# Recurrence of a two-layer RWKV-7/GLA trunk: operands in PSUM, small products moved between VectorE and GpSimd, and two Newton levels of the inverse without TensorE's identity products

### Which function is being tuned?

```python
def _wkv7_scan(r, w, k, kk, a, v, s0):
    def step(s, inp):
        r_t, w_t, k_t, kk_t, a_t, v_t = inp
        s_kk = jnp.einsum('zbhvk,zbhk->zbhv', s, kk_t)
        s = (s * w_t[..., None, :] - s_kk[..., :, None] * (kk_t * a_t)[..., None, :]
             + v_t[..., :, None] * k_t[..., None, :])
        return s, jnp.einsum('zbhvk,zbhk->zbhv', s, r_t)
...
# in _mixer_conv_wkv: decay and iclr from low-rank products, then
    k_mod = heads(kf[None] * (1.0 + (iclr - 1.0) * k_a))
    o, s_fin = _wkv7_scan(...)            # both directions z
    o = _unorient(o)
    gn = ((o - mu) * lax.rsqrt(var + GN_EPS)).reshape(b, t, WKV_W) * ln_w + ln_b
    bonus = jnp.sum(rh[None] * k_mod * r_k, axis=(0, -1))[..., None] * vh
    o_wkv = (gn + bonus.reshape(b, t, WKV_W)) * jax.nn.silu(zw.astype(f32))
```

### What does the change do?

- Y of levels 4 and 5 is summed by VectorE (2Y plus the bank) as in levels 1 to 3; the products with I22 and ScalarE's two copies are gone.
- The bonus's two one-column matmuls on the two parts of RKB become one of two columns; VectorE sums the pair in a reduce, and GpSimd adds the halves of the tokens once per round.
- The tanh of the gate is written back into its PSUM bank and read there by VectorE; the product of KK and exp(bk) is made by GpSimd (xb), and VectorE's b1 is gone.
- The factors FT and WLE are made by GpSimd in one tensor_tensor (and one copy in odd steps); the decayed state XS and the output OUT are made by VectorE, and the carried state lies in PSUM (DSP) behind the sums of CH1.
- pe_so is split in two, and the lists of the four engines are reordered. GpSimd's list of a step is now xb, ao, ro, km, ko, ff, pr, tk, nm.

The diff, cut to its core (further waits of the same kind are left out):

```diff
@@ -574,10 +573,9 @@
         tt(pool, ID2[:], IDB[:, 0:64], IDB[:, 64:128], ALU.add).then_inc(*pool.tick('id2'))
-        pool.h.tensor_copy(out=RKB[:, 0:8], in_=VEC[:, V_RK:V_RK + 8]).then_inc(*pool.tick('rk0'))
+        pool.h.tensor_copy(out=RKB[:, 0:16:2], in_=VEC[:, V_RK:V_RK + 8]).then_inc(*pool.tick('rk0'))
         pool.wait_ge('pool', 'rk0')
-        tt(pool, RKB[:, 8:16], VEC[:, V_RK:V_RK + 8], RKB[:, 0:8], ALU.subtract).then_inc(*pool.tick('rk'))
-        ts1(pool, I22[:], ID2[:], 2.0, ALU.mult).then_inc(*pool.tick('i22'))
+        tt(pool, RKB[:, 1:16:2], VEC[:, V_RK:V_RK + 8], RKB[:, 0:16:2], ALU.subtract).then_inc(*pool.tick('rk'))
...
@@ -724,7 +722,7 @@
     def pe_ta(pe, c, m):
-        claim(pe, GA, ('act', 'ta', c, m))
+        claim(pe, GA, ('dve', 'bo', c, m))
...
@@ -749,11 +747,10 @@
                 for q in range(2):
-                    o = 4 * a + 2 * q + p
-                    for k in range(2):
-                        for h in range(2):
-                            x = mm(pe, PS[GB][hs(h), o:o + 1], PRB[hs(h), 2 * a + p, q * 64:(q + 1) * 64],
-                                   RKB[hs(h), 8 * k + 2 * c + p:8 * k + 2 * c + p + 1], k == 0, k == 1)
+                    o = 2 * (4 * a + 2 * q + p)
+                    jj = 2 * (2 * c + p)
+                    for h in range(2):
+                        x = mm(pe, PS[GB][hs(h), o:o + 2], PRB[hs(h), 2 * a + p, q * 64:(q + 1) * 64], RKB[hs(h), jj:jj + 2], True, True)
...
@@ -806,13 +811,10 @@
         bank = INV[m % 2]
-        claim(pe, bank, ('dve' if k < 4 else 'act', 'y', c, m, k))
+        claim(pe, bank, ('dve', 'y', c, m, k))
         for s in range(8):
-            if k >= 4:
-                for h in range(2):
-                    mm(pe, PS[bank][hs(h), 64 * s:64 * s + 64], I22[hs(h), :], Y[m % 4][hs(h), s, :], True, False)
             for h in range(2):
-                x = mm(pe, PS[bank][hs(h), 64 * s:64 * s + 64], GI[m % 2][hs(h), s, :], Y[m % 4][hs(h), s, :], k < 4, True)
+                x = mm(pe, PS[bank][hs(h), 64 * s:64 * s + 64], GI[m % 2][hs(h), s, :], Y[m % 4][hs(h), s, :], True, True)
...
@@ -831,24 +834,28 @@
     def pe_u(pe, c, i):
-        pe.wait_ge('act', 'y', c, i // 2, 5)
+        pe.wait_ge('dve', 'y', c, i // 2, 5)
         claim(pe, CH0, ('act', 'uu', c, i))
         for u in range(4):
...
         x.then_inc(*pe.tick('uu', c, i))
-    def pe_so(pe, c, i):
+    def pe_sv(pe, c, i):
         m, e = i // 2, i % 2
-        claim(pe, CH0, ('act', 'ob', c, i) if i < 16 else ('dve', 'ob', c, i))
-        claim(pe, CH1, ('dve', 'dd', c, m) if e else ('dve', 'xp', c, m))
+        pe.wait_ge('act', 'uu', c, i)
         pe.wait_ge('act', 'bkt', c, i)
+        claim(pe, CH1, ('dve', 'xp', c, m) if e == 0 else ('dve', 'xs', c, m + 1) if m < 15 else ('dve', 'out', c, 7))
         for u, (z, p) in enumerate(UZ):
             for h in range(2):
...
                 x = mm(pe, PS[CH1][hs(h), u * 64:(u + 1) * 64], BKT[e][hs(h), u, 1, :], Vs[hs(h), chunk(z, i), p, :], False, True)
         x.then_inc(*pe.tick('ss', c, i))
+    def pe_oo(pe, c, i):
+        m, e = i // 2, i % 2
+        claim(pe, CH0, ('act', 'ob', c, i) if i < 16 else ('dve', 'ob', c, i))
...
@@ -871,11 +878,12 @@
         pe_u(pe, c, 2 * m) if S else None
+        pe_ny(pe, c, m + 1, 4) if B else None
         pe_th(pe, c, m + 5) if T else None
-        pe_ny(pe, c, m + 1, 4) if B else None
         pe_scb(pe, c, 2 * m + 7) if N else None
         pe_ny(pe, c, m + 2, 1) if A else None
-        pe_so(pe, c, 2 * m) if S else None
+        pe_sv(pe, c, 2 * m) if S else None
+        pe_oo(pe, c, 2 * m) if S else None
...
@@ -884,11 +892,12 @@
         pe_ny(pe, c, m + 2, 2) if A else None
-        pe_ta(pe, c, m + 5) if T else None
         pe_u(pe, c, 2 * m + 1) if S else None
         pe_n0(pe, c, m + 3) if N else None
         pe_g(pe, c, m + 2, 2) if A else None
-        pe_so(pe, c, 2 * m + 1) if S else None
+        pe_ta(pe, c, m + 5) if T else None
+        pe_sv(pe, c, 2 * m + 1) if S else None
+        pe_oo(pe, c, 2 * m + 1) if S else None
...
@@ -1015,12 +1026,9 @@
         act.wait_ge('pe', 'ta', c, m)
-        if m == 0:
-            act.wait_ge('pool', 'kkf', c, 7)
-        else:
-            act.wait_ge('dve', 'bo', c, m - 1)
-        act.h.activation(out=T512[1][:], in_=PS[GA][:], func=ACT.Tanh, scale=0.5).then_inc(*act.tick('ta', c, m))
+        act.h.activation(out=PS[GA][:], in_=PS[GA][:], func=ACT.Tanh, scale=0.5).then_inc(*act.tick('ta', c, m))
...
@@ -1075,21 +1083,18 @@
         act_th(act, c, m + 5) if T else None
-        act_ny(act, c, m + 1, 4) if B else None
         act_ob(act, c, 2 * m) if S and m < 8 else None
         act_g(act, c, m + 1, 4) if B else None
         act_g(act, c, m + 2, 1) if A else None
         act_z0(act, c, 2 * m + 1) if S else None
-        act_ny(act, c, m + 1, 5) if B else None
         act_uu(act, c, 2 * m + 1) if S else None
         act_ear(act, c, m + 5) if T else None
...
         act_ob(act, c, 2 * m + 1) if S and m < 8 else None
         act_ta(act, c, m + 5) if T else None
-        if B:
-            act_bkt(act, c, 2 * m + 2)
-            act_bkt(act, c, 2 * m + 3)
+        act_bkt(act, c, 2 * m + 2) if B else None
+        act_bkt(act, c, 2 * m + 3) if B else None
...
@@ -1181,62 +1188,35 @@
-    def dve_ff(dve, c, m):
-        dve.wait_ge('act', 'ebk', c, m)
-        dve.wait_ge('pool', 'ft0')
-        if m == 0 and c:
-            dve.wait_ge('pool', 'out', c - 1, 7)
-            dve.wait_ge('pool', 'xs', c - 1, 15)
-            dve.wait_ge('dve', 'sb', c - 1, 30)
-        a, b = 2 * pos_of(0, m), 2 * pos_of(1, m)
-        one = bass.AP(CF, C_ONE, [[NCF, 128], [0, 2]])
-        stt(dve, FT[:, 4 * m + 4:4 * m + 6], EAR[:, a:a + 2, 128], MSK[:, 4, 2 * m + 1:2 * m + 2], one, ALU.mult, ALU.mult).then_inc(*dve.tick('ff0', c, m))
-        stt(dve, FT[:, 4 * m + 2:4 * m + 4], EBK[:, b:b + 2, 128], MSK[:, 5, 31 - 2 * m:32 - 2 * m], one, ALU.mult, ALU.mult).then_inc(*dve.tick('ff', c, m))
-        if m % 2:
-            stt(dve, bass.AP(WLE, m // 2, [[16, 128], [8, 2]]), EAR[:, a:a + 2, 128], 1.0, one, ALU.mult, ALU.mult).then_inc(*dve.tick('wle', c, m // 2))
     def dve_gg(dve, c, m):
         dve.wait_ge('act', 'ta', c, m)
         if m == 0:
             dve.wait_ge('pool', 'kkf', c, 7)
         else:
+            dve.wait_ge('pool', 'ko', c, m - 1)
             dve.wait_ge('pool', 'pr', c, m - 1)
         for p in range(2):
             jj = 2 * c + p
-            stt(dve, q22(T512[2][:])[:, :, p, :], q22(T512[1][:])[:, :, p, :], HW[:, 32 + jj:33 + jj],
-                bass.AP(HW, 40 + jj, [[48, 128], [0, 2], [0, 128]]), ALU.mult, ALU.add).then_inc(*dve.tick('gg', c, m, p))
-    def dve_b1(dve, c, m):
-        dve.wait_ge('dve', 'gg', c, m, 1)
-        dve.wait_ge('pool', 'kkf', c, 7)
-        a2 = T512[1][:].rearrange("p (a k) -> p a k", a=2)
-        stt(dve, a2, a2, 1.0, KKp(m).rearrange("p a b t -> p a (b t)"), ALU.add, ALU.mult).then_inc(*dve.tick('b1', c, m))
+            ts2(dve, q22(T512[2][:])[:, :, p, :], q22(PS[GA][:])[:, :, p, :], HW[:, 32 + jj:33 + jj], HW[:, 40 + jj:41 + jj], ALU.mult, ALU.add).then_inc(*dve.tick('gg', c, m, p))
     def dve_b2(dve, c, m):
-        dve.wait_ge('dve', 'b1', c, m)
-        dve.wait_ge('act', 'ebk', c, m)
+        dve.wait_ge('act', 'ta', c, m)
+        dve.wait_ge('pool', 'xb', c, m)
         wait_opb(dve, c, m)
         for a in range(2):
-            z = a if m < 8 else 1 - a
-            stt(dve, opb4(m, 2)[:, a], q22(T512[1][:])[:, a], 1.0, EBK[:, 2 * a:2 * a + 2, 1 - z:129 - z], ALU.mult, ALU.mult).then_inc(
+            stt(dve, opb4(m, 2)[:, a], q22(PS[GA][:])[:, a], 1.0, q22(T512[1][:])[:, a], ALU.add, ALU.mult).then_inc(
                 *(dve.tick('bo', c, m) if a else dve.tick('bo0', c, m)))
     def dve_bon(dve, c, m):
         lo, hi = lohi(m)
-        b8 = bass.AP(LB, 128 + 4 * lo, [[256, 128], [4 * (hi - lo), 2], [1, 4]])
-        s8 = PS[GB][:, 0:8].rearrange("p (a k) -> p a k", a=2)
+        b8 = bass.AP(LB, (128 if m < 8 else 192) + 4 * lo, [[256, 128], [4 * (hi - lo), 2], [1, 4]])
         dve.wait_ge('pe', 'bon', c, m)
-        if m < 8:
-            if m == 0 and c:
-                dve.wait_ge('pool', 'bv', c - 1, 3)
-            dve.h.tensor_copy(out=b8, in_=s8).then_inc(*dve.tick('bon', c, m))
-        else:
-            dve.wait_ge('dve', 'bon', c, 15 - m)
-            tt(dve, b8, b8, s8, ALU.add).then_inc(*dve.tick('bon', c, m))
+        if m == 0 and c:
+            dve.wait_ge('pool', 'bv', c - 1, 3)
+        dve.h.tensor_reduce(out=b8, in_=PS[GB][:, 0:16].rearrange("p (a k s) -> p a k s", a=2, k=4), axis=AX.X, op=ALU.add).then_inc(*dve.tick('bon', c, m))
     def fac(m):
-        return bass.AP(FT, 4 * m, [[132, 128], [2, 2], [1, 2], [0, 64]])
+        return bass.AP(FT, 2 * m, [[132, 128], [66, 2], [1, 2], [0, 64]])
...
@@ -1274,34 +1254,54 @@
+    DSP = PS[CH1][:, 256:512]
     def dve_sb(dve, c, i):
         m = i // 2
```

(168 more changed lines are left out.)

### Where does the old version spend its time?

How to read it: one execution, slowest core, us unless ns; L and a number is a source line. 1 busy time by engine, 2 the same in 40 slices (tenths; PEclk the granted TensorE clock), 3 DMA queues, 4 the chain that set the end, 5 groups by cost and what they waited for, 6 DMA issues and landing times.

```text
span 2319.9 us, 83345 instructions; the slowest of 8 cores (2306.7 to 2319.9 us)
## 1 busy us (share of the span) xinstructions
PE 1810.9 (78%) x35232; PEld 1183.4 (51%) x35232; DVE 1409.0 (61%) x2232; ACT 1000.1 (43%) x1906; POOL 952.4 (41%) x926
## 2 busy tenths in 40 slices
PE   1589999787877588887758878667788858899665
PEld 0244444456765156777426667624577743344332
DVE  1576643168993458887255888534788844424565
ACT  2432220435654334565432556433366533445553
POOL 0333332266671336665134666322766523211220
PEclk9999999968997787798777899878698979999778
DMA  9456526002000000200000110000000036210202
GB/s 262 117 120 131 120 58 171 10 2 33 9 9 14 0 6 12 36 9 14 6 1 6 24 27 9 13 3 5 3 18 9 12 82 162 37 37 19 64 19 82
DMA packets 45719, 102.78 MB, mean 44 GB/s; under 512 B 4196, under 2 KB 16868, under 8 KB 43560
## 3 DMA queue, kind: packets, MB, share of 16 engines
q1 hardware_dynamic: 29064, 66.44, 9.0%
q0 software_dynamic: 16288, 31.00, 8.8%
HBM read 107.45 MB, written 20.97 MB: 55 GB/s over the span
## 4 chain that ended last, share of the span: by engine, by line
PE 58%; DVE 13%; issue 12%; ACT 8%; POOL 5%; DMA 3%; DVEq 0%; SPq 0%; ACTq 0%; POOLq 0%
PE ps L305 58%; DVE E L322 4%; POOL E L319 3%; DMA E<-ada 3%; DVE E L319 3%; POOL G L319 2%; DVE G L319 2%; ACT E L309 1%; ACT T L1023 1%; ACT E L310 1%; DVE G L322 1%; DVE FT L322 1%; DVE T L316 1%; POOL T L319 1%; DVE GST L1142 0%
## 5 line engine op out<-in xcount | busy, mean ns | idle before, releaser
L305 PE MATMUL ps<-E 64*64 64x64 bf16 (+1 forms) x18556 | 620.2, 210 | 168.8 <-issue 66.3
L305 PEld LDWEIGHTS ps<-E 64*64 64x64 bf16 x18556 | 538.2, 120 | 241.6 <-issue 224.0
L309 ACT ACTIVATE E<-ps 128x512 bf16<-128x512 f32 (+2 forms) x744 | 402.8, 568 | 413.6 <-PE ps L305 410.6
L305 PE MATMUL ps<-HT,E 128*128 128x512 bf16 (+1 forms) x1312 | 289.5, 383 | 24.0 <-ACT E L309 13.2
L319 DVE TENSOR_TENSOR E<-ps,CB 128x512 bf16<-128x512 f32 x336 | 226.6, 684 | 88.5 <-PE ps L305 87.9
L319 POOL TENSOR_TENSOR E<-E,ID 128x512 bf16<-128x512 bf16 x128 | 156.1, 1219 | 256.0 <-DVE E L319 236.6
L305 PE MATMUL ps<-G,E 64*64 64x64 bf16 (+2 forms) x3516 | 242.6, 213 | 14.7 <-issue 8.3
L305 PE MATMUL ps<-HT,G 128*128 128x512 bf16 x832 | 219.0, 420 | 16.4 <-ACT E L1001 16.4
L305 PEld LDWEIGHTS ps<-HT,E 128*128 128x128 bf16 (+1 forms) x1312 | 128.7, 99 | 182.5 <-issue 33.1
L305 PEld LDWEIGHTS ps<-G,E 64*64 64x64 bf16 (+1 forms) x3516 | 187.8, 119 | 43.4 <-issue 35.5
L319 POOL TENSOR_TENSOR E<-G,E 128x512 bf16<-128x512 bf16 (+1 forms) x80 | 97.6, 1220 | 172.9 <-ACT E L1034 92.4
(11 more groups left out here) (199 smaller groups left out, 3002.4 us busy)
## 6 DMA issues: line engine op xcount, KB each, us to landing
E<-ada SPq DMA_DIRECT2D x48, 512.0 KB, 6.1
G<-xT SPq DMA_DIRECT2D x8, 1024.0 KB, 21.8
E<-ewt POOLq DMA_DIRECT2D x32, 256.0 KB, 8.9
x<-G SPq DMA_DIRECT2D x32, 256.0 KB, 2.5
G<-ewt POOLq DMA_DIRECT2D x32, 256.0 KB, 4.8
E<-ewout POOLq DMA_DIRECT2D x2, 2048.0 KB, 18.1
o_wkv<-E SPq DMA_DIRECT2D x32, 128.0 KB, 1.8
G<-x SPq DMA_DIRECT2D x4, 1024.0 KB, 22.2
```

Of the source, the lines that this page charges most:

```text
L305: return pe.h.matmul(out, lhsT, rhs, start=start, stop=stop)
L309: return act.h.activation(out=out, in_=in_, func=ACT.Copy)
```

### How long did it take before?

| | |
|---|---|
| time, median of 3 runs | 2334.94 us (2332.67 to 2393.77) |
| the profiled execution's own time | 2321.44 us |
| its span, slowest core | 2319.9 us (cores 2306.7 to 2319.9) |
| granted TensorE clock, mean of the slowest core | 0.87 |
| TensorE busy | 1810.9 us, 78% |
| VectorE busy | 1409.0 us, 61% |
| ScalarE busy | 1000.1 us, 43% |
| GpSimd busy | 952.4 us, 41% |

### Faster or slower?

Slower: a run takes 7.9% more time than it did.

The change made the kernel 7.9% slower: 2518.59 and 2518.99 us, ratio to the kernel before 1.0793, 95% interval 1.0746 to 1.0839. Now and then the cores of one die run some per cent slower at a lower clock, whatever the kernel (two of these four runs did, with 2552.04 and 2557.64 us, so the median of the four is 2535.51), and the times and ratios here leave such runs out.

What follows compares the result with a forecast made beforehand. The prediction took TensorE to remain the bound of the pair steps, at about 106 of 150 us. 64 full steps at 1.7 us saved, about 110 us, off 2335 gave 2225 us, range 2165 to 2285.

Steps and rivals of the forecast that it cites:

- TensorE loses the identity products and half of the bonus's, 1.9 us a step: Pair steps, 150 us stretch: TensorE sheds 15.7 us of identity products and about half of the bonus's 7.0, 19 us.
- VectorE gets some 25 us in 150 less to do: Pair steps: VectorE's removed and cheaper operations, less added sums, XS and OUT, bring it from 132.4 to about 107 us.
- the 0.45 us estimated: VectorE's operand product, read from PSUM, was to fall from 1124 ns to about 0.45 us, giving 13 us a stretch.
- TensorE remains the bound, so what it sheds comes off the path: Pair steps: TensorE, at about 106 of 150 us, stays the bound; 64 full steps save 1.7 us each, about 110 us.
- Levels 4 and 5 now wait behind the state sums: In VectorE's list these levels queue behind the state sums; one reason to take slightly less than 1.9 us a step.
- the extreme of the other side: Waits in VectorE's and GpSimd's lists hold TensorE up 2 us or more a step; about 2345 us; chance within 2%: 0.11.
- The gate in PSUM: Pair steps, VectorE: the operand product read from PSUM gives 13 us a stretch, the gate, 704 ns an operation, 4 more.
- A denser TensorE may be granted less clock: Pair steps: a denser TensorE may get less than its 0.86 clock; one reason to take slightly less than 1.9 us.

### Why was the prediction wrong?

The forecast was 2225 us (2165 to 2285), from TensorE as the bound with 1.9 us a step less to do; measured was 2519.

The main cause of the outcome is where three entries stand in the engines' ordered lists, above all the new sums in VectorE's. The change gave VectorE the sums of levels 4 and 5 and put level 4's behind the second score and two state sums; its product was ready 5.3 us before VectorE added it, and TensorE then stood 1.1 us in that step for it. Moving that one entry forward took the kernel from 1.079 to 1.027 times the time before; moving two more (level 5's sum behind level 2's, and the decay products behind the first state sums in TensorE's list) took it to 0.983, 2288 us, with exactly the same work.

Point by point:

- *TensorE loses the identity products and half of the bonus's, 1.9 us a step.* Right as work: 3072 matmuls fewer. But they were not turned into time. TensorE's busy time rose from 1810.9 to 1881.3 us, since the granted clock in the pair steps fell from 0.85 to about 0.70, and its idle time rose by 127 us.
- *VectorE gets some 25 us in 150 less to do.* Right: over the whole kernel its busy time fell by 170 us, and the operand product took 413 ns, near the 0.45 us estimated. It was worth nothing by itself: with levels 4 and 5 summed by TensorE and ScalarE as before and the decay products placed late, so with VectorE lighter still, the kernel took 1.018 times the time before. VectorE was busy 88% of a stretch before, but TensorE hardly waited for its sums (2.3 us in 150); in this kernel the full engine was not the bound.
- *TensorE remains the bound, so what it sheds comes off the path.* This is the step that failed. Busy shares cannot show it. A pair step is a loop of dependences through four ordered lists: Y G on TensorE, the sum, the next G. Before, the sum of levels 4 and 5 was a matmul and a copy on ScalarE, and TensorE waited 0.7 us in 150 for ScalarE's copies; after, the sum waited behind operations that wait for TensorE. The kernel before with only this part of the change took 1.058 times its time, and there TensorE stood 2.12 us in one step for level 4's sum.
- *Levels 4 and 5 now wait behind the state sums, for which, and for the clock, 0.2 us of the 1.9 was held back.* The mechanism was seen and its size was missed: TensorE waited 20.0 us in eight steps for VectorE's sums, 2.5 us a step, against 2.3 us in about ten steps before. In the step looked at these were waits of 0.5, 1.1 (level 4) and 1.1 us (level 2, whose sum stands behind that of level 5); the bank's 1.5 us and the low clock came on top. Even the 2 us a step that was taken as the extreme of the other side gave only 2345 us.
- *The gate in PSUM* was costed only as a faster read. It also holds the bank until VectorE has read it, so TensorE waited some 1.4 us in each step with the decay products that go to the same bank (11.5 us in eight steps). The wait was there with the tanh in the bank and gone (1.4 us in 150) with the tanh written to SBUF. The Trainium skill, "PSUM — Partial Sum Buffer", section "PSUM bank collisions raise a hardware error", says that two engines may not access one bank in the same partitions at the same time. Here the decay products overwrite the very columns that VectorE reads, so the wait is needed in any case, and no run here shows the rule by itself. Moving the decay products later took the ratio from 1.079 to 1.045. But putting the gate back alone, which also gives VectorE more to do, left it at 1.080: the lost time went to the sums instead. The causes lie in one loop, so neither their savings nor their costs add.
- *A denser TensorE may be granted less clock.* The other way round: the kernel with more holes was granted less, 0.80 in the mean against 0.87 before, and with the same matmuls but the three entries moved it was 0.87 again. An estimate of what that cost: the identity products had been busy 99.6 us before and the bonus's products 18 us more than they are now, so without them 1693 of the 1810.9 us would be left; 1881.3 were measured. The same matmuls took some 188 us longer at the low clock, which is more than the 127 us of added idle time; the two together, less the 118 us that the missing matmuls saved, are the 197 us between the spans. With six useless matmuls a step put into the hole the mean clock rose from 0.80 to 0.86 and the time fell by 58 us to 2460 (one run). The Trainium skill, "TensorE: Matmul & The Clock Gate", section "What's actually happening", says that the clock is throttled by default and activity releases it. By that rule added work can pay for itself, and the run with the filler agrees.

That the idea was sound is shown too: both with the decay products late, the kernel with levels 4 and 5 summed as before took 1.018 times the time before, and the one with VectorE's sums at the better places 0.983. That is 80 us less, of the 99.6 us that the identity products had kept TensorE busy. Even so the gain over the kernel before was 1.7%, not the 4.7% forecast. Where the other 3% stayed was not tried. In the better kernel TensorE still waited 8.5 us in 150 for VectorE's sums, and the rest of the change still cost 1.8% at its places in the lists when the levels were summed as before; the cause of that is open.

### What carries over to other kernels?

Before handing work to another engine, write down what stands ahead of it in that engine's list and what those entries wait for; the price of the move is the time until that place is reached, not the operation's own 0.7 us. When a change saves work and the time rises, compare idle before each engine's groups first, and try moving single entries of the lists before undoing the change: here one line was worth 131 us. A result left in PSUM keeps its bank from the next writer for as long as the slowest reader takes.

### What did the runs show of the hardware?

- In each of four steps in a row of the changed kernel (1002 to 1065 us) the granted clock was 0.50 for 3 to 9 us, behind TensorE's wait for the gate's bank. In the step shown above that wait was 1.46 us in one piece, and the clock fell from 1.00 to 0.50. Float32 matmuls of 128 columns then took 421 ns each in the mean of 150 us at a clock of 0.72, against 323 ns in a stretch of the kernel before at 0.86.
- VectorE's scalar_tensor_tensor on 128x2 operands in SBUF took 1081 ns in the mean before. In one step two of them took 3.23 us, from 949.3 to 952.5 us, while GpSimd's operations ran one behind the other until 952.4; the one of the same form into WLE, at 952.47 with GpSimd idle, took 150 ns. Whether GpSimd is the cause was not tried.
- The operand product of 256 columns took 1124 ns with both tensors in SBUF in the kernel before, 802 ns with both in SBUF in the changed kernel with the gate put back, and 413 ns with one in PSUM. The gate's own operation went the other way: 534 ns read from PSUM, 405 ns from SBUF in the kernel with the gate put back.
